# Two raw slabs and four low-part slabs in place of four and two

### What does this kernel compute?

```python
for i in range(DEPTH):
    hn = rms_norm(h, norm_mix[i])
    h = h + mixer_i(hn, w_in, ..., w_out)           # fox, gla, hgrn2, fox
    xt = rms_norm(h, norm_ffn[i])
    q = (xt @ w_q).reshape(N, 8, 2, 128)            # scores, top 16 of 128 twice, top 16 of the pairs
    hid = gelu(einsum('tpkd,td->tpk', u[experts], xt))
    h = h + einsum('tpk,tpkd->td', gates * hid, v[experts])
```

### Which lines change?

Three ring sizes stand in one line. `raw` gets two slots instead of four and `lo` four instead of two; `hi` keeps four. The memory is the same. Nothing else is edited; the waits follow from the sizes.

```diff
-RAW, HI, LO = 4, 4, 2
+RAW, HI, LO = 2, 4, 4
```

### Where does the old version spend its time?

The page is one execution under the profiler, slowest core; times in us unless marked ns, Lnnn a source line. Parts: engine busy times, 40 slices in busy tenths (PEclk is TensorE's granted clock), DMA queues, the critical chain, the costliest instruction groups (busy, mean ns, idle before and its releaser), DMA issues.

```text
span 3856.1 us, 73667 instructions
## 1 busy us (share of the span) xinstructions
PE 3832.3 (99%) x25312; PEld 3370.9 (87%) x25312; DVE 2913.3 (76%) x4967; ACT 1876.9 (49%) x2758; POOL 145.2 (4%) x182
## 2 busy tenths in 40 slices
PE   9999999999999999999999999999999999999999
PEld 7899988888889988888888999888888899988887
DVE  6688788865669888885567888888656688888855
ACT  5544444444544444444454444444445544444444
POOL 1000000000400000000120000000001000000000
PEclk9999999999999999999999999999999999999999
DMA  5355555555435555555542555555555355555555
GB/s 197 115 175 177 173 173 175 174 190 191 164 131 169 180 174 170 176 177 191 193 151 88 177 177 173 171 175 176 188 193 172 126 169 180 174 174 174 174 191 174
DMA packets 182666, 659.74 MB, mean 171 GB/s; under 512 B 20087, under 2 KB 20087, under 8 KB 182032
## 3 DMA queue, kind: packets, MB, share of 16 engines
q1 hardware_dynamic: 181904, 653.87, 50.8%
q0 software_dynamic: 640, 4.29, 0.3%
HBM read 657.03 MB, written 1.05 MB: 171 GB/s over the span
## 4 chain that ended last, share of the span: by engine, by line
PE 97%; DVE 2%; ACT 0%; issue 0%; POOL 0%; DVEq 0%; POOLq 0%; ACTq 0%
PE ps L1618 15%; PE ps L1651 15%; PE ps L1622 15%; PE ps L1625 15%; PE ps L1655 8%; PE ps L1637 7%; PE ps L1642 7%; PE ps L1638 7%; PE ps L1991 3%; PE ps L1980 1%; PE ps L1601 1%; PE ps L1603 1%; PE ps L1602 1%; PE ps L1933 0%; PE ps L1908 0%
## 5 line engine op out<-in xcount | busy, mean ns | idle before, releaser
L908 DVE TENSOR_TENSOR lo<-raw,hi 128x1024 fp32r<-128x1024 f32 x1229 | 1503.4, 1224 | 835.8 <-PE ps L1625 522.7
L537 ACT CAST hi<-raw 128x1024 fp32r<-128x1024 f32 x1243 | 1278.9, 1053 | 856.7 <-PE ps L1625 811.9
L1618 PE MATMUL ps<-hi,xx 128*128 128x512 f32 x2560 | 694.7, 393 | 2.4 <-DVE xx L915 2.1
L1622 PE MATMUL ps<-hi,xx 128*128 128x512 f32 x2560 | 685.1, 389 | 0.0
L1625 PE MATMUL ps<-lo,xx 128*128 128x512 f32 x2560 | 684.9, 389 | 0.0
L1651 PE MATMUL ps<-xx,hi 128*128 128x512 f32 x2496 | 635.1, 396 | 0.9 <-DVE xx L915 0.9
L1625 PEld LDWEIGHTS ps<-lo,xx 128*128 128x128 f32 x2560 | 480.6, 188 | 101.3
L1622 PEld LDWEIGHTS ps<-hi,xx 128*128 128x128 f32 x2560 | 480.6, 188 | 101.3
L1618 PEld LDWEIGHTS ps<-hi,xx 128*128 128x128 f32 x2560 | 474.2, 188 | 97.5 <-DVE xx L915 2.7
L1637 PE MATMUL ps<-xx,hi 128*128 128x256 f32 x2136 | 528.0, 285 | 3.9 <-ACT hi L537 2.8
L1638 PE MATMUL ps<-xx,hi 128*128 128x256 f32 x2136 | 525.8, 283 | 0.0
(11 more groups left out here) (247 smaller groups left out, 2925.3 us busy)
## 6 DMA issues: line engine op xcount, KB each, us to landing
raw<-in_stream SPq DMA_DIRECT2D x1243, 512.0 KB, 3.3
big<-in_sk POOLq DMA_DIRECT2D x4, 1024.0 KB, 6.9
resid<-in_x SPq DMA_DIRECT2D x2, 512.0 KB, 3.6
out<-resid SPq DMA_DIRECT2D x4, 256.0 KB, 2.1
prm<-in_prm POOLq DMA_DIRECT2D x1, 59.0 KB, 5.8
big<-in_wup POOLq DMA_DIRECT2D x1, 34.0 KB, 3.4
```

The costliest lines, as they stand in the source:

```text
L537: nc.scalar.copy(hi[:, base % HI, :], raw[:, k, :]).then_inc(s_hi, 1)
L908: nc.vector.tensor_tensor(lo[:, base % LO, :], raw[:, base % RAW, :], hi[:, base % HI, :], ALU.subtract).then_inc(s_lo, 1)
L1618: nc.tensor.matmul(o, xhi[:, c, t], hi[:, base % HI, w], start=start, stop=False)
L1622: nc.tensor.matmul(o, xlo[:, c, t], hi[:, base % HI, w], start=False, stop=False)
```

### How long did it take before?

| what | before |
|---|---|
| time, median of 3 runs | 3856.85 us (3856.31 to 3857.61) |
| the profiled execution, its own time | 3857.82 us |
| its span | 3856.1 us |
| PE (TensorE) busy | 3832.3 us, 99% |
| DVE (VectorE) busy | 2913.3 us, 76% |
| ACT (ScalarE) busy | 1876.9 us, 49% |
| DMA share, mean rate | 50.8%, 171 GB/s |
| row-step matmuls, 4 per slab and line (L1618, L1622, L1625) | 2560 each, 640 slabs |
| sum-step matmuls, 8 per slab and line (L1651, L1655) | 2496 each, 312 slabs |
| column-step matmuls, 8 per slab and line (L1637, L1638, L1642) | 2136 each, 267 slabs |

### Faster or slower?

The kernel now needs 3.6% more time.

The change made the kernel slower: 3995.49 us (median of 4 runs, 3991.28 to 3997.52) after 3857.09 us. The ratio is 1.0357, 95% interval 1.0345 to 1.037. The forecast was 3965 us, between 3885 and 4090. The profiled execution took 3991.28 us, with a span of 3989.5 us, 133.4 us over the span before.

The account below looks back on a forecast made before the run. TensorE, busy 99% of the span, was taken to set the time, with slabs arriving too slowly from two raw slots. Losses of 41, 38 and 33 us, together about 110, gave 3965 us, 8 times in 10 between 3885 and 4090.

Parts of the forecast that it names:

- The loop, and the second half of `v`: Raw slot's load, round, split: 5.7 to 5.8 us, two slots allow 2.88 us per slab against 2.72; 256 slabs lose 41 us.
- The projections: About 150 row slabs, with VectorE and ScalarE doing other things between splits, lose perhaps 0.25 us each, 38 us.
- First half of `v`, sum steps, column steps and queries: Pace just above the loop, but VectorE's lumps of 1 to 2 us delay reloads: 0.04 us on 830 slabs, 33 us.
- Lo slots shorten nothing: On TensorE, extra lo slots and run-ahead for VectorE gain nothing, as it already finds its low parts ready.
- The other side: Landing shrinks to 3.0 us, loop closes at 2.72 us per slab, time stays 3857 us; chance within 0.2% 0.09.

### Why was the prediction right?

The kernel took 3995.5 us after 3857.1, a loss of 138 us (133.4 in the profiled run, from which the parts below are read); the forecast was 3965 us, a loss of about 110, for the right reason. **The main cause is the trip of a raw slot**: load, round and split follow each other, 5.86 us in the trace of one trip, so with two slots no slab can come sooner than every 2.93 us, while TensorE uses one every 2.72 us in the second half of `v`. With four slots the same trip would allow one every 1.47 us, so it did not show. With one slot the stages of the PEER layers took 5.87 to 5.93 us per slab and the kernel 7531.7 us; with rounding and splitting overlapped, the loads untouched, it took 3919.2 us; with the ring counted in half slabs, in the same memory, 3864.7 us, and 3862.9 us with two of VectorE's splits moved earlier as well.

- **The loop, and the second half of `v`.** I put the trip at 5.7 to 5.8 us from its three pieces and an estimate for hand-overs, 2.88 us per slab, and a loss of 41 us on 256 slabs. The mechanism was right and the size too small: the stage ran at 2.95 us per slab and lost 59.7 us. The pieces were right (1.05, 1.23 and 3.2 us); the term too small is the hand-overs, for which I had no row: 0.1 to 0.2 us in the forecast, 0.37 us in the traced trip. Over a pace of 2.72 us, 0.07 us per slab is nearly half as much again.
- **The projections.** Forecast 38 us, measured 32.2 us with the mixers' cores. The 0.25 us per slab behind the forecast was a guess without a row, so that it came close is partly luck. Overlapping rounding and splitting gave nothing back here (31.4 us stayed), loads of half the bytes left 12.4 us and the ring of half slabs 3.3 to 3.5; which of the engines' other work held up the reloads was not tried by itself.
- **First half of `v`, sum steps, column steps and queries.** I forecast 33 us, spread over 830 slabs, because lumps of VectorE's work would delay reloads. The total of 41.7 us is close by luck, for the step that spread it was wrong. The first half of `v` (2.99 us per slab) and the sum steps (3.05) lost 0.5 and 0.8 us: they are slower than the loop, and what had been rounded and split ahead covered the lumps (with two lo slots in place of four they lost 3.7 and 2.4 us). Most sits in the column steps (32.3 us), and 25.2 us of that in one step of each layer, where TensorE paused for 4.5 to 5.4 us. With two slots, ScalarE's rounding of slab 59 waited for a load that waited for VectorE's split of slab 57; the Exp for the gates (the weights of the picked experts) stood behind that rounding; and VectorE split slab 58 only after the gates. With two splits moved ahead of the gates the kernel took 3972.7 us, 22.8 less than the change. The queries lost 8.1 us, nearly all at their first step of each layer. In the first layer's trace ScalarE there waits 2.23 us for the load of a slab to round, and only then makes TensorE's inputs for that step; this order was not tried by itself.
- **Lo slots shorten nothing.** Four raw with four lo slots were not run; the trace before shows no wait of TensorE for a low part, which agrees. But beside two raw slots they do help: with two lo slots the kernel took 4010.4 us, 15 us more.
- **The other side.** I feared that landings would shrink to 3.0 us once loads hardly overlap and close the loop at 2.72 us, so that nothing would be lost. The median fell only from 3.3 to 3.2 us.

### What carries over to other kernels?

A ring has two numbers: how far it lets work run ahead, and the trip of one slot divided by the number of slots. Moving slots from one ring to the next kept the first (raw plus lo was six before and after) and broke the second. Add up a slot's trip, with every hand-over, and compare it with the pace of each stage, not with the average: here 3.10 us per slab over the whole kernel hides 2.72 in one stage. Where slots are dear, freeing them in halves gave nearly all of it back (3864.7 us), and a short ring should make you read every engine's fixed order for waits that now close a circle.

### What did the runs show of the hardware?

Landing time grew far less than the size: with two slots, 512 KB landed in 3.2 us and 256 KB in 2.7 (medians). In the ring of half slabs, where up to four loads of 256 KB can be in flight, they took 2.9 to 3.0 us. For 512 KB, one, two or four slots made little difference (medians of 3.2 to 3.3 us).

The pauses of TensorE in the column steps cost more than their length: 19.9 us of pauses, 25.2 us lost in those steps. After the pause of 4.91 us in the first layer, the changed kernel's windows (us; busy time and instructions of TensorE, its weight loads, VectorE, ScalarE and GpSimd; granted clock; DMA share and GB/s) show the clock mostly at its lower level, 1.2 GHz, and then back at 2.4:

```profile
409.60:413.00 3.40, 3.40 (x18) 3.40 (x19) 1.09 (x1) 0.00 (x0) 0.00 (x0) 0.58 0.69 194
413.00:416.00 3.00, 3.00 (x28) 3.00 (x27) 1.23 (x1) 1.75 (x2) 0.00 (x0) 1.00 0.32 130
```

Eight low-part matmuls took 2.07 us right after the pause and 1.12 us in the next step. The clock has no part in the main loss: over the second half of `v` it was granted at 1.00 in all four layers, before and after the change. Over the whole run the mean granted clock was 0.995, against 1.000 before (0.997 with the pauses at step 58 gone): about 1% of the span at half speed, 40 us, so I estimate that at most some 20 us of the loss come this way, as a consequence of the pauses. With one raw slot the mean was 0.867; what that cost was not separated, but nearly every slab there waited for its load in any case.
